# Hybrid encoder step on eight cores: the order of VectorE's and TensorE's work around the attention of layer 0 and in cross attention

**Profiler page.** One profiled execution on the slowest core, in us unless ns is written; L12 is line 12 of the kernel. 1 busy time (PEld: TensorE's weight loads), 2 busy tenths in 40 slices (PEclk: granted clock), 3 DMA queues, 4 the chain that ended last, 5 costly groups with the idle time before them and its releaser, 6 DMA issues.

```text
span 681.6 us, 12561 instructions; the slowest of 8 cores (669.2 to 681.6 us)
## 1 busy us (share of the span) xinstructions
PE 648.6 (95%) x5170; PEld 593.7 (87%) x5170; DVE 335.9 (49%) x980; ACT 118.4 (17%) x360; POOL 108.2 (16%) x121
## 2 busy tenths in 40 slices
PE   4999979999699999999999999999999999999997
PEld 2566758788588999979999999999999799999996
DVE  1899993563699600442433333453343344334444
ACT  1141001433210104120211111110011221111112
POOL 2586502205691000001000000000000010000000
PEclk9999999999799999999999999999999999999999
DMA  9980567998336996738988888888897278888982
GB/s 256 306 238 10 156 200 191 133 231 222 143 83 193 287 304 224 257 124 251 329 275 288 284 279 289 274 256 281 288 287 238 70 266 281 283 299 288 296 303 87
DMA packets 48376, 159.30 MB, mean 234 GB/s; under 512 B 6464, under 2 KB 12112, under 8 KB 47184
## 3 DMA queue, kind: packets, MB, share of 16 engines
q1 hardware_dynamic: 39312, 136.26, 62.8%
q0 software_dynamic: 3280, 15.29, 9.5%
q10 hardware_dynamic: 5728, 6.95, 3.1%
HBM read 150.05 MB, written 9.35 MB: 234 GB/s over the span
## 4 chain that ended last, share of the span: by engine, by line
PE 70%; DVE 15%; issue 7%; DMA 4%; POOL 2%; ACT 1%; SPq 0%; POOLq 0%; ACTq 0%; DVEq 0%
PE PS L835 39%; PE PS L843 18%; PE PS L881 5%; DMA WU<-in_w 2%; DMA TMR<-scratch_tm 2%; PE PS L858 2%; DVE PR L371 1%; DVE X L677 1%; DVE XG L683 1%; PE PS L1156 1%; PE PS L1118 1%; DVE UJ L430 1%; POOL UG L1323 1%; DVE ERP L375 1%; DVE KVB L693 1%
## 5 line engine op out<-in xcount | busy, mean ns | idle before, releaser
L835 PE MATMUL PS<-XG,W 128*128 128x136 f32 (+3 forms) x2048 | 248.2, 278 | 2.4 <-DVE XG L683 2.3
L835 PEld LDWEIGHTS PS<-XG,W 128*128 128x128 f32 x2048 | 241.3, 189 | 4.3 <-DVE XG L683 3.4
L843 PE MATMUL PS<-HID,W 128*128 128x136 f32 (+2 forms) x768 | 95.3, 277 | 0.0
L843 PEld LDWEIGHTS PS<-HID,W 128*128 128x128 f32 x768 | 91.2, 189 | 0.0
L757 DVE TENSOR_TENSOR G<-PS,RSTD 128x106 f32<-128x106 f32 (+1 forms) x44 | 11.7, 267 | 128.1 <-PE PS L835 122.8
L924 PE MATMUL PS<-XC,WU 128*128 128x384 f32 (+1 forms) x192 | 60.8, 476 | 9.4 <-DMA XC<-in_ctx 9.4
L924 PEld LDWEIGHTS PS<-XC,WU 128*128 128x128 f32 x192 | 37.4, 196 | 31.4 <-DVE WU L367 9.4
L881 PEld LDWEIGHTS PS<-W,MR 128*128 128x128 f32 x512 | 59.3, 195 | 2.2 <-issue 2.1
L881 PE MATMUL PS<-W,MR 128*128 128x128 f32 x512 | 60.1, 279 | 0.0
L835 PE MATMUL PS<-MR,W 128*128 128x256 f32 x256 | 58.0, 383 | 0.7 <-issue 0.7
L835 PEld LDWEIGHTS PS<-MR,W 128*128 128x128 f32 x256 | 47.8, 190 | 10.0 <-issue 3.1
(11 more groups left out here) (294 smaller groups left out, 688.1 us busy)
## 6 DMA issues: line engine op xcount, KB each, us to landing
W<-in_w SPq DMA_DIRECT2D x244, 512.0 KB, 5.4
KVB<-in_smemkv POOLq DMA_DIRECT2D x4, 1024.0 KB, 9.4
XC<-in_ctx SPq DMA_DIRECT2D x4, 768.0 KB, 16.9
scratch_uj<-UJ ACTq DMA_DIRECT2D x4, 532.0 KB, 4.9
UG<-scratch_uj POOLq DMA_DIRECT2D x8, 266.0 KB, 16.7
WU<-in_w SPq DMA_DIRECT2D x4, 512.0 KB, 13.6
out_memkv<-KVS ACTq DMA_DIRECT2D x8, 256.0 KB, 10.0
TMR<-scratch_tm POOLq DMA_DIRECT2D x1, 2048.0 KB, 14.3
```

What stands on the lines that cost most here:

```text
L835: mm = pe.matmul(out, w[:, k * P:(k + 1) * P], rhs(k), start=k == 0, stop=k == KT - 1)
L843: mm = pe.matmul(acc(o, h), w[:, o * P:(o + 1) * P], x, start=first and o % 3 == 0, stop=closes is not None, skip_group_check=True)
```

**Old kernel.**

| what | value |
|---|---|
| three timed runs | 681.80, 698.82, 699.61 us (median 698.82) |
| profiled execution, its own time | 683.47 us |
| its span (slowest core, core 6) | 681.6 us |
| spans of the eight cores | 669.2 to 681.6 us |
| TensorE busy, of the span of core 6 | 648.6 us, 95% |
| VectorE busy | 335.9 us, 49% |
| ScalarE busy | 118.4 us, 17% |
| GpSimd busy | 108.2 us, 16% |
| DMA | 159.30 MB, mean 234 GB/s |

**Task.**

```python
for layer in range(DEPTH):                       # DEPTH = 2
    h = rms_norm(x, norm_mix[layer])
    if layer % 2 == 0:
        proj = h @ w_in_even                     # u | q | k | v
        y_a, h_re, h_im = s5_mixer(u, ...)       # diagonal complex state space, scan over time
        y_b = swa_attention(rope(q), rope(k), v, past_k, past_v, sinks, start)
        x = x + concatenate([y_a, y_b]) @ w_out_even
    else:
        gate_b, gate_c, z = split(h @ w_in_odd)
        x = x + (gate_b * causal_conv(gate_c * z)) @ w_out_odd
    h = rms_norm(x, norm_xattn[layer])
    x = x + cross_attention(h, mem_k[layer], mem_v[layer], wq, wo)   # 4 heads, 256 memory tokens
    h = rms_norm(x, norm_ffn[layer])
    x = x + conv_ffn(h, ...)
y = rms_norm(x, norm_final)                      # the new caches and states are outputs too
```

**Change tried.** Seven edits, all of them of order or of place in PSUM:

- `toeplitz()` moves on VectorE from behind the softmax of the fourth query tile to behind that of the fifth.
- The three operations that make `PI` move from ahead of the last four evacuations of `u` to between the operations on keys and values.
- On TensorE the impulse products move behind all six projections.
- All three sums of squares use bank 7, with other waits to match.
- The wait for the first norm moves from the first `kv` unit to the second.
- `Rk` and the transposes of the values exchange a pair of waits.
- In cross attention VectorE normalises a head ahead of the two query evacuations that it stood behind.

```diff
-            cv[l] = [... "mx0", "q4", "q5", "rc0", "nm0", "mx1", "q6", "q7", "rc1", "nm1", "vb", ...]
+            cv[l] = [... "mx0", "rc0", "nm0", "q4", "q5", "mx1", "rc1", "nm1", "q6", "vb", "q7", ...]
@@ VectorE, powers @@
             do(dv.tensor_tensor(PR[:], PR[:], T3[:], ALU.subtract))
-            do(dv.tensor_tensor(PI[:], pw(AR, 0), ch(BBI), ALU.mult))
-            do(dv.tensor_tensor(T3[:], pw(AI, 0), ch(BBR), ALU.mult))
-            mark["P"] = do(dv.tensor_tensor(PI[:], PI[:], T3[:], ALU.add))
             for t in range(4):
                 spread(2, t)
...
             ev(dv.tensor_tensor(QR[:, 0, :], PS[:, 0, 0:TAIL], tail, ALU.mult), "kr")
+            do(dv.tensor_tensor(PI[:], pw(AR, 0), ch(BBI), ALU.mult))
             dv.wait_ge(w_used, NTH["in", "v"] + 1)
...
             ev(dv.tensor_tensor(KB[:, 0:TAIL], QR[:, 0, :], COS[:], ALU.mult), "kc")
+            do(dv.tensor_tensor(T3[:], pw(AI, 0), ch(BBR), ALU.mult))
             q_scaled(0)
...
             ev(dv.tensor_tensor(KB[:, AHEAD_T:TAIL], KB[:, AHEAD_T:TAIL], PASTK[:], ALU.add), "kp")
+            mark["P"] = do(dv.tensor_tensor(PI[:], PI[:], T3[:], ALU.add))
@@ VectorE, attention @@
                 if i in (1, 2):
                     half_rotation(64, i - 1)
-                if i == 3:
-                    toeplitz()
-
+
+            toeplitz()
             for quarter in range(4):
@@ VectorE, cross attention @@
                 for h in range(3):
                     largest(h, PS[0:AW - h0, 5 + h % 2, 0:NMEM], NX[0:AW - h0, h % 2, :])
+                    normalised(h)
                     if h < 2:
                         query(2 * h + 4)
+                        if h == 1:
+                            blend(1, "vb")
                         query(2 * h + 5)
-                    normalised(h)
-                    if h == 1:
-                        blend(1, "vb")
@@ TensorE, kv_unit @@
                 elif n == 0:
                     pe.wait_ge(mem_ld, 16)
+                if n == 1:
                     pe.wait_ge(xrs, 1)
@@ TensorE, inputs_u @@
                         if c:
-                            pe.wait_ge(kv_copy, c + 1)
-                        if c == 2:
-                            pe.wait_ge(xrs, 2)
-                        pe.matmul(PS[:, 6 + c % 2, ...], ONES[:], ACC[...], ...).then_inc(xtot, 1)
+                            pe.wait_ge(kv_copy, 2 * c)
+                        pe.matmul(PS[:, 7, ...], ONES[:], ACC[...], ...).then_inc(xtot, 1)
@@ TensorE, project @@
                     if x == "v":
                         pe.wait_ge(attn_ld, 16 * 7)
-                        pe.wait_ge(xrs, 6)
+                        pe.wait_ge(kv_copy, KV_FIRST)
                         rotate("Rk", 6, TAIL, 0, ["kr"])
                     if x == "q0":
                         pe.wait_ge(*pv.at("vp"))
-                        pe.wait_ge(kv_copy, KV_FIRST)
+                        pe.wait_ge(xrs, 6)
...
-                    if x in ("q0", "q1"):
-                        impulse(int(x[1]))
                     if x == "q1":
                         rotate("Rq0", 6, ROW, 1, ["qr0", "ks"])
-                    if x == "q2":
-                        pe.wait_ge(vb_copy, 1)
-                        rotate("Rq1", 7, ROW, 0, ["qr1"])
-                        impulse_turned()
+                pe.wait_ge(vb_copy, 1)
+                impulse(0)
+                impulse(1)
+                rotate("Rq1", 7, ROW, 0, ["qr1"])
                 rotate("Rq2", 6, ROW, 1, ["qr2", "qs0"])
+                impulse_turned()
                 rotate("Rq3", 7, ROW, 0, ["qr3", "qs1"])
@@ ScalarE, rstd @@
-                act.activation(RS[:, PCH[c]], PS[:, 6 + c % 2, 0:cols], ACT.Ln, ...)
+                act.activation(RS[:, PCH[c]], PS[:, 7, 0:cols], ACT.Ln, ...)
```

More of the change, by code:

```diff
@@ L326, in build @@
             kv_ld[l] = [sem(f"x{l}_{x}_loaded") for x in ("keys", "values")]
-            cv[l] = Events(sem(f"x{l}_vec"), ["q0", "q1", "kb", "q2", "q3", "mx0", "q4", "q5", "rc0", "nm0", "mx1", "q6", "q7", "rc1", "nm1", "vb",
+            cv[l] = Events(sem(f"x{l}_vec"), ["q0", "q1", "kb", "q2", "q3", "mx0", "rc0", "nm0", "q4", "q5", "mx1", "rc1", "nm1", "q6", "vb", "q7",
                                               "mx2", "rc2", "nm2", "mxB", "mx3", "rcB", "rc3", "nm3", "obB"])
@@ L929, in inputs_u @@
                         if c:
-                            pe.wait_ge(kv_copy, c + 1)
-                        if c == 2:
-                            pe.wait_ge(xrs, 2)
-                        pe.matmul(PS[:, 6 + c % 2, 0:PCH[c].stop - s0], ONES[:], ACC[:, c % 2, 0:PCH[c].stop - s0], start=True, stop=True).then_inc(xtot, 1)
+                            pe.wait_ge(kv_copy, 2 * c)
+                        pe.matmul(PS[:, 7, 0:PCH[c].stop - s0], ONES[:], ACC[:, c % 2, 0:PCH[c].stop - s0], start=True, stop=True).then_inc(xtot, 1)
             def project():
@@ L1440, in rstd @@
                 act.wait_ge(xtot, c + 1)
-                act.activation(RS[:, PCH[c]], PS[:, 6 + c % 2, 0:cols], ACT.Ln, bias=EPSC[:], scale=1.0 / D).then_inc(xrs, 1)
+                act.activation(RS[:, PCH[c]], PS[:, 7, 0:cols], ACT.Ln, bias=EPSC[:], scale=1.0 / D).then_inc(xrs, 1)
                 act.wait_ge(xrs, 2 * c + 1)
```

**Forecast.** TensorE bounds the kernel; removing its idle stretches and slow clock brings core 2 from 671.9 to about 664 us, core 6 from 681.6 to about 665. With 2 us from span to time and 1 to 2 us of jitter: 668 us, range 661 to 685.

**Outcome.** Change in run time: -1.5%.

| what | before | after |
|---|---|---|
| executions of the timing | 681.80, 698.82, 699.61, 680.73 us | 670.63, 671.60, 670.79, 671.16 us |
| ratio, with 95% interval | | 0.985 (0.9826 to 0.9874) |
| profiled execution: its own time, span | 683.47, 681.6 us | 670.63, 668.8 us |
| spans of the eight cores | 669.2 to 681.6 us | 662.6 to 668.8 us |
| TensorE busy, of the span | 648.6 us, 95% | 644.1 us, 96% |

The two executions of before near 699 us are left out of the ratio: in such executions two or more cores show a lower granted clock (the share of TensorE's full clock that the chip lets through) in a part of the span. 681.3 us, the mean of the other two, is compared with 671.0: the change gains 10 us, 1.5%.

A forecast was written before the change was run, and what follows sets the result against it.

The forecast's parts named there:

- the likeliest case that it named: Whole kernel: faster by over 2%, chance 0.52, against 0.44 for within 2% and 0.04 for slower.
- The wait for k and the slow clock behind it: TensorE's 3.9 us wait for k's evacuation and 1.7 us of slow q0 matmuls go: about 5.6 us on every core.
- the earlier first unit of memory keys (`kv`): The first kv unit starts earlier on TensorE, which gives under 1 us.
- Cross attention: TensorE's two waits for the normalised head in cross attention go, 1.7 us in all.
- The Toeplitz copy: Copy moved behind the fifth tile's softmax: about 9.6 us less on core 6, only bringing it down to the others.
- 1 to 2 us of jitter: Weight loads: what is left after the gains, added to the time; such jitter had cost core 0 2.5 us.
- 2 us from span to time: Whole kernel: 2 us added to the forecast core spans of about 664 and 665 us to get the time.
- The other side named in the prediction: Weights and scratch traffic lag a denser TensorE; some core loses 15 us or more, time 685 us; slower: chance 0.04.

**Why the prediction was right about the waits it removed and wrong about the slowest core.**

The main cause of the gain: TensorE no longer waits for the evacuation of k behind VectorE's work on the powers, and waits less in cross attention. From the first sum of squares to the transposes of the powers, 84.8 us became 78.3 (core 2; 6.4 us is the median gain of the eight cores), and each of the two cross attentions lost 1.6 us. On another chip, at full clock, the kernel with the powers, the impulse products and the sums changed and the rest put back took 673.5 us, the whole change 670.6, and the kernel before 679.35 in its one execution at full clock: some 6 and 3 us. The first time measured was 671.0 us, ratio 0.985 (0.9826 to 0.9874). The prediction was 668 us, 2.0% under the 681.3 of before; the likeliest case that it named, over 2% faster, did not come.

**The wait for k and the slow clock behind it: right.** The prediction gave 5.6 us for the wait and the slow matmuls behind it, and under 1 us for the earlier first unit of memory keys (`kv`); 6.4 was measured in the median of the cores. TensorE idled 3.94 us there and query q0's 16 matmuls then took 3.74 us; after the change it does not idle and they take 2.07 (the prediction took 2.1 us from q1, which shows 2.18). The page "TensorE: Matmul & The Clock Gate" of the Trainium skill (part 1) says that the clock is gated to 1.2 GHz when the array is idle and let through at 2.4 GHz when it is busy; the trace agrees, with nearly twice the time for the same 16 matmuls behind the idle time. On core 4 of before the wait was 2.2 us and q0's matmuls took 2.07 us already, and this core gained only about 3 us. On core 6 the first `kv` unit came 0.9 us earlier, and a wait of 0.4 us for an evacuation of `u` (`UJ`) that the forecast had not named took some of it back. The edits of this part were not run one by one; that moving the work on `PI` is what ends the wait for k is read from the timelines, where VectorE reaches k at 91.6 us in place of 99.1.

**Cross attention: right in kind, twice the size forecast.** 1.7 us were forecast from the two waits in the list, 0.85 us in each layer. It was 1.6 us in each layer, 3.3 together. The list counts idle time between pipelined matmuls, whose ends are modelled: it showed 0.85 us ahead of the transposes of the second head, but from the start of the last query unit to those transposes 2.92 us became 1.91, 1.0 less. A wait of 0.29 us ahead of the last scores went too, which the sum had left out, and 0.3 us in steps too small for the list.

**The Toeplitz copy: a stall of core 6 and a little of core 0, not of the kernel.** It was forecast that about 9.6 us go on core 6 and that this only brings it down to the others, and so it was (80.5 to 71.0 us from the transposes to the Toeplitz products; core 0 lost 3.6 us there, and six of the eight cores had 71.0 before the change as well). The kernel with the copy at its old place and the powers changed took 672.8 to 674.0 us in four executions, and the profiled one has no stall on any core: the copy waited at most 0.8 us for its data. The 2.9 us between that kernel and the whole change are no more than the two cross attentions give on every core (3.3 us), so the copy's move does not show in the median. Whether such stalls are rare, or whether the other edits already remove them, is open: the copy was moved alone only at low granted clocks.

**The step that failed: "1 to 2 us of jitter" for the weight loads.** The prediction brought the cores to spans of 664 and 665 us and then added 2 us from span to time and 1 to 2 us for this jitter. The last term was about 5 us, and it is not jitter. Of each two neighbouring cores one ends at 662.8 us and the other at 668.1 (medians of four executions), and the slowest of the eight at 669.2. On the two slowest cores of the profiled execution the last weights for `wo`, the output projection of cross attention in layer 0, are 2.0 and 2.6 us late and the matmuls behind are slow (5.60 us for 32 on core 2, where 3.93 is the time without a wait): the stretch from the first `wo` product to the next norm takes 22.0 and 22.8 us against 18.4, and up to 1 us more is lost at `out_b`, the attention's half of the output projection before. The prediction had the row: it names the 2.5 us that core 0 of before waited there. But it did not add the slow matmuls behind this wait, as it had done for k. Core 0 lost 4.4 us in that stretch and core 3, which waited 2.6 us, 4.2.

What makes the weights late are two loads of 1 MB each, of layer 1's memory keys and values, issued at the first and fifth `wo` block: on core 2 of after they took 46% of the DMA time of 296 to 312 us, beside 55% for the weights, which took 10.9 us to land (5.2 us with the two loads out of the way). With these loads issued at the sixth `wq` block, into a stretch with idle DMA, the kernel took 666.1 us in place of 670.6, with the slower cores at 663.6 in the median, and no core lost time in the closing `wo` products (18.4 us on all eight). The other side named in the prediction, that weights do not keep up with a denser TensorE, is thus real, but it was there before: core 3 of before had a span of 678.7 us. Counted from that core, 678.7 less 9.6 plus 2 us from span to time gives 671.1, the time that was measured.

The two misses lean against each other, and that is luck: cross attention gave 1.6 us more than forecast, the late weights took some 4 us more. So 668 came within 3 us of 671.0, where with cross attention alone put right it would have been over 4 us off.

Why one core of two? The page "HBM Reference" of the Trainium skill (Specifications (TRN2)) says that two cores share one stack of memory and its bandwidth, about 716 GB/s. The spans agree with such pairs: cores 0 and 1, 2 and 3, and so on, end 5.2 us apart in the median, where cores 1 and 2, 3 and 4, and so on, are 2.0 us apart. But the pair did not reach that figure: from 295 to 310 us cores 2 and 3 of after moved 282 and 315 GB/s, 597 together, with the DMA engines of both busy all the time. That the core that falls behind gets less than its share was not tested by itself.

**What to carry to other kernels.**

Take the slowest core in several executions as the base of a forecast, and ask what holds it there: a gain on another core, or a stall that only one core shows in one execution, need not be a gain in time. Price every wait with the slow matmuls behind it: 2.5 us of waiting cost 4.4 here. A wait for weights that stands at the same place on several cores and in several executions is not to be written off as chance; look at what else was issued to the DMA engines within its landing time, and move that load into a stretch where the DMA share is near zero, which was worth 4.4 us here for one changed wait. Work on VectorE that nobody needs yet belongs behind the evacuation that TensorE waits for.

**What the runs showed of the hardware that was not expected.**

The gain differs between chips with different clocks. On a chip where TensorE is granted 0.90 in the mean, the kernel before takes 732.65 us. The powers' part gains nothing there (1.0006, 0.998 to 1.0031), and the whole change with the two loads moved gains 0.5%; at 0.99 to 1.00, on another chip, that kernel gains 13 us (679.35 to 666.1 us), 1.9%. The traces show one reason: the wait for k, 2.2 to 3.9 us on all eight cores at full clock, is 0.9 and 1.0 us on two cores and gone on the other six at 0.90, in the kernel with only cross attention changed, which has the old order of the powers. TensorE comes later to the evacuation of k there, so the wait was mostly gone before it was removed. The rest went into the clock itself or into waits that were not followed up; that is open, and so is what else differs between the chips.

Low granted clocks came for two cores or for a whole die: 0.81 from 110 to 180 us on core 0 in the kernel with only the Toeplitz copy moved, and 0.82 in the mean of the whole span on four cores in one execution of before, at 789.37 us. The page "TensorE: Matmul & The Clock Gate" of the Trainium skill (part 1) tells of a limit to 13/16 of 2.4 GHz, that is 0.81, once three cores of a die run dense matmuls. The value agrees with those rows. That all dense work on eight cores must run at it does not: in all four executions of after all eight cores had mean clocks of 0.996 to 1.000, with TensorE busy 96% of the span.
